# Loads of one DMA queue spread over the chunks of a delta-rule scan, and a head's keys issued one item sooner

## The chip, the cores and the metric

The kernel runs on the 8 cores of one Trainium2 chip. Each core computes two tiles of 128 output rows; no core waits for another. The metric is the device time in microseconds of the slowest core, lower is better.

## What is computed

One decoder block on x of shape (1, 2048, 1024), in float32. The normalised input goes through one wide projection that feeds three causal mixers; their outputs are gated, projected, merged and projected again:

```python
h = rms_norm(x, norm_pre)
proj = einsum('bld,dn->bln', h, w_in)
y_a = gdn_branch(...)         # gated delta rule: conv, l2 norm, chunked scan over a state
y_b = diff_attn_branch(...)   # two softmax maps per head, p = p0 - lam * p1, ALiBi penalty
y_c = short_conv_branch(...)  # b * conv3(c * x_in)
branch_out = einsum('blkw,kwd->blkd', stack(y_a, y_b, y_c), w_branch)
merged = sum(sigmoid(merge_logits) * branch_out)
out = x + rms_norm(merged @ w_out, norm_post)
```

The delta rule walks over the sequence: the state of a chunk is the decayed old state plus keys times new values. The attention has 4 heads; a row of a head needs all earlier keys and values of that head.

## The kernel before

Every program is straight-line code written by hand: each engine has its own list of instructions, and semaphores order the engines. Nothing reorders them. The stages, with the times of the slowest core:

1. Projections that every core needs for the whole sequence (keys and values of both mixers, 16 units named `FULL`), up to about 420 us. Beside them the Gram matrices of 16 chunks and the small inverses are made and stored to memory.
2. The **chunk loop**, `for c in range(TILES + 1)` with 16 chunks of 128 rows, from about 440 to 665 us. TensorE does the chain of small products of the delta rule for all chunks. Between these it computes the **owns**, the 56 projections (`OWNS`) that only the core's own two tiles need, 24 passes of a matmul each for one own. `CHUNK_OWNS[c]` says which owns stand in chunk c, by the counts in `OWN_COUNTS`.
3. The **attention**, 8 items j (head `j // 2`, own tile `j % 2`), with more owns between. Item j+1's scores are computed while item j's probabilities are turned and multiplied with the values. The first index is -1: `att_owns(-1)` are two owns that stand before item 0, and `ATT_COUNTS` gives item 0 one own and the next ones two.
4. Merge and output projection, to the end at 864 us.

**The query work** of the delta rule for the core's own tiles stands in three consecutive chunks: `Q_SQUARES` (ScalarE squares them), `Q_ROWS` (TensorE sums the squares; scaled, decays) and `Q_GRAM` (own queries times own keys `kT_own`, times decays made from `cumB_own`). In the two latter chunks there is one own instead of two, so that the query work fits.

**The loads** of stages 2 and 3 stand in one list on SyncE's queue (SPq in the rows). A waiting load holds back all that stand behind it. In chunk c's part of the list come: for every own o of the chunk, a wait until its matmuls are done and then the weights of own o+4 (`w_slot`, L670); then `load_chunk(c + 2)`, whose DMAs (`vT`, `kT_c`, `low`, `ktok`, and four for `Ts`, L773 to L791) wait for buffers that chunk c+1 sets free; then whatever else has its place there. TensorE opens a chunk with the product of `Ts` and `pairM`, so chunk c+2 can't open before its `Ts` has landed.

The other loads of these stages:

- `kT_own` and `cumB_own`, 256 KB each and one of each for both own tiles, stand in chunk `Q_ROWS - 4`.
- `alibi` (128 x 3072 floats, the distance penalties) is used only by the attention.
- `load_queries(first, end)` fills `q_in` with attention queries of heads first to end-1, two DMAs. `load_keys(h, parts)` fills `k_in[h % 2]`, 1 MB for each of the two parts. `load_values(h)` is 1 MB.
- The place of `k_in1`, the buffer of heads 1 and 3, is used by the delta rule until the chunk loop is over. So head 1's keys can't be loaded before `early_over`, which stands in the last pass of the loop.

The scores of item 2 (`scores(2, 0, ...)`, L1282 in the rows) are the first to use head 1's keys; TensorE waits there for `k_ld[1]` and for `q_rest_ld`. L1305 is the turning of probabilities. L1036 is the helper of the small products in the chunks, and L1030 to L1032 are the three passes of a projection. L1831 and L1834 are helpers of VectorE.

Of the kernel before, what the change touches and what calls it, by code (L numbers as in the profile page):

```python
# [28 lines left out]
P = 128  # L29
# [4 lines left out]
H = BW // P  # L34
R = 512
RB = SEQ // R
TILES = SEQ // P
OWN = SEQ // CORES
OWN_TILES = OWN // P
# [21 lines left out]
COL_SC = COL_ATT + 4 * BW  # L61
# [45 lines left out]
Q_SQUARES, Q_ROWS, Q_GRAM = 11, 12, 13  # L107
OWN_COUNTS = [2] * Q_ROWS + [1, 1, 2, 2, 4]
# [88 lines left out]
def build(nc, x_pieces, x_own, consts_in, vecs_in, w_full, w_ab_in, w_own, alibi_in, a_log, dt_bias, lam_vecs,  # L197
          norm_post, w_branch, w_out, out):
    with ExitStack() as ctx:
# [311 lines left out]
        wb_ld += [(A["alibi_ld"], 16), (A["q_ld"], 32)]  # L511
# [103 lines left out]
        def _(sp):  # L615
# [186 lines left out]
            for c in range(TILES + 1):  # L802
                for o in CHUNK_OWNS[c]:
                    store_own(o - 1)
                    load_own(o + 4)
                    if c == TILES and o == CHUNK_OWNS[c][1]:
                        early_over(sp)
                        load_values(0)
                if c + 2 < TILES:
                    load_chunk(c + 2)  # L810
                if c == Q_ROWS - 4:
                    for t in range(OWN_TILES):
                        own = OWN_SLOTS[t]
                        sp.dma_start(kT_own[t][:, :, :], kv_saved[0:H, :, own * P:(own + 1) * P].rearrange("u p r -> p u r")
                                     ).then_inc(kT_ld[t], 16)
                        sp.dma_start(cumB_own[t][:, :, :], cum_rows[own].partition_broadcast(P)).then_inc(cumB_ld[t], 16)
                if c == Q_GRAM + 1:

                    own_queries_over(sp)
                    all_stored(sp)  # L820
                    load_queries(0, 1, A["q_ld"])
                    load_keys(0, [0])
                if c == TILES - 1:
                    load_keys(0, [1])
                if c == Q_ROWS:
                    sp.dma_start(alibi_all[:, :], alibi_in).then_inc(A["alibi_ld"], 16)
# [27 lines left out]
            for j in range(-1, ITEMS + 1):  # L854
# [11 lines left out]
                if j == -1:  # L866
                    load_queries(1, H, A["q_rest_ld"])
# [3 lines left out]
                if j == 0:  # L871
                    load_keys(1)
# [956 lines left out]
        def _(dve):  # L1829
# [360 lines left out]
            def biased(j, m):  # L2190
                h, t, p = j // OWN_TILES, j % OWN_TILES, j % 2
                groups = item_groups(j)
                if m == 0:

                    dve.wait_ge(A["alibi_ld"], 16)
                    need(dve, A["alibi"], j - 1)
                    if j >= 2:
                        dve.wait_ge(A["turn"], turns_to_probs(j - 2))
# [180 lines left out]
```

## Time and profile before

| | us |
|---|---|
| median of 3 runs | 863.62 |
| all three | 863.62, 940.21, 860.05 |
| the profiled execution | 865.99 |
| span of its slowest core (core 0) | 864.2 |
| spans of all cores | 851.9 to 864.2 |

The span runs from the first to the last instruction of one core; the 1.8 us between it and the execution's time lie outside. The run of 940.21 us was a disturbed one. What the chip did is read from this one profiled execution, whose time is 2.4 us above the median.

### The profile page before, as it was taken

The numbers are of one execution on the slowest core, as the hardware profiler recorded it, in microseconds if no ns is written. First come the engines' busy times: TensorE is split into PE (matmuls) and PEld (weight loads), VectorE is DVE, ScalarE is ACT, GpSimd is POOL, SyncE is SP. The second block draws the span as 40 slices with busy tenths as digits, with TensorE's granted clock in tenths as the row PEclk, the third lists the DMA queues.
The fourth block names the chain that finished last, engine by engine and source line by source line (L and its number), as shares of the span: only waits on it lengthen the run. The fifth ranks groups of instructions, "written<-read, shape, count | busy, mean of one in ns | idle before, by whom it ended". The sixth has DMA issues, their size and how long they took to land.

```text
span 864.2 us, 13459 instructions; the slowest of 8 cores (851.9 to 864.2 us)
## 1 busy us (share of the span) xinstructions
PE 810.3 (94%) x5077; PEld 705.9 (82%) x5077; DVE 499.7 (58%) x910; ACT 345.3 (40%) x671; POOL 360.8 (42%) x221
## 2 busy tenths in 40 slices
PE   4999999999998978999989999989999689999997
PEld 3677888888886867888879999979999588989885
DVE  5893958655322259779643335544634546574894
ACT  5761213111463653400222243233534536556762
POOL 3781110111342432111446665647754546454620
PEclk9999999999999989999999999999999889999999
DMA  7421322124597978451687667686787947835881
GB/s 207 161 98 49 116 80 74 73 75 119 123 238 202 251 213 233 143 149 51 181 231 189 181 178 208 192 192 176 211 220 225 246 142 211 201 104 177 264 285 49
DMA packets 113904, 145.17 MB, mean 168 GB/s; under 512 B 32240, under 2 KB 80560, under 8 KB 110384
## 3 DMA queue, kind: packets, MB, share of 16 engines
q1 hardware_dynamic: 105696, 123.31, 51.4%
q10 hardware_dynamic: 8144, 21.01, 7.0%
q8 instruction: 41, 0.67, 0.3%
q14 instruction: 23, 0.19, 0.1%
HBM read 107.55 MB, written 36.73 MB: 167 GB/s over the span
## 4 chain that ended last, share of the span: by engine, by line
PE 72%; DMA 10%; DVE 9%; SPq 4%; issue 3%; ACT 2%; POOL 0%; DVEq 0%; ACTq 0%
PE bank L1030 17%; PE bank L1031 17%; PE bank L1032 17%; PE bank L1036 9%; DMA low_all<-dec 6%; DVE s_buf L1834 3%; PE bank L1282 2%; PE bank L1070 2%; DVE inv_prod L1831 2%; PE bank L1305 1%; PE bank L1320 1%; PE bank L1257 1%; PE bank L1233 1%; DVE gated L1831 1%; SPq L791 1%
## 5 line engine op out<-in xcount | busy, mean ns | idle before, releaser
L910 POOL TENSOR_TENSOR w_r<-w_slot,w_r 128x1024 fp32r<-128x1024 f32 x68 | 171.3, 2519 | 230.4 <-ACT w_r L1423 227.9
L1030 PE MATMUL bank<-xT_hi,w_r 128*128 128x512 f32 x512 | 205.9, 402 | 11.2 <-DVE xT_lo L1834 9.1
L1031 PE MATMUL bank<-xT_lo,w_r 128*128 128x512 f32 x512 | 201.5, 394 | 0.0
L1032 PE MATMUL bank<-xT_hi,w_r 128*128 128x512 f32 x512 | 201.5, 393 | 0.0
L1423 ACT ACTIVATE w_r<-w_slot 128x1024 fp32r<-128x1024 f32 (+1 forms) x74 | 74.6, 1028 | 156.7 <-DMA w_slot<-w_full 76.3
L1030 PE MATMUL bank<-xo_hi,w_r 128*128 128x256 f32 (+1 forms) x448 | 132.4, 296 | 1.6 <-POOL w_r L910 0.8
L1031 PE MATMUL bank<-xo_lo,w_r 128*128 128x256 f32 (+1 forms) x448 | 127.6, 285 | 0.0
L1032 PE MATMUL bank<-xo_hi,w_r 128*128 128x256 f32 (+1 forms) x448 | 127.3, 284 | 0.0
L1030 PEld LDWEIGHTS bank<-xT_hi,w_r 128*128 128x128 f32 x512 | 97.5, 190 | 34.4 <-DVE xT_lo L1834 10.9
L1032 PEld LDWEIGHTS bank<-xT_hi,w_r 128*128 128x128 f32 x512 | 97.4, 190 | 21.0
L1031 PEld LDWEIGHTS bank<-xT_lo,w_r 128*128 128x128 f32 x512 | 97.5, 190 | 20.5 <-issue 1.0
L1030 PEld LDWEIGHTS bank<-xo_hi,w_r 128*128 128x128 f32 x448 | 85.8, 191 | 3.9 <-POOL w_r L910 1.0
L1031 PEld LDWEIGHTS bank<-xo_lo,w_r 128*128 128x128 f32 x448 | 85.7, 191 | 0.9 <-issue 0.5
L1032 PEld LDWEIGHTS bank<-xo_hi,w_r 128*128 128x128 f32 x448 | 85.8, 192 | 0.0
L1834 DVE SCALAR_TENSOR_TENSOR stage<-raw,vec,stage 128x2048 f32<-128x2048 f32 x24 | 66.7, 2777 | 0.9
L1831 DVE TENSOR_TENSOR inv_prod<-inv_Tt,inv_L 128x2 f32<-128x2 f32 (+45 forms) x122 | 44.9, 408 | 9.9 <-DMA inv_L<-low_all 9.8
L910 POOL TENSOR_TENSOR raw<-raw,stage 128x512 fp32r<-128x512 f32 x16 | 17.5, 1093 | 78.0 <-ACT stage L1423 78.0
L910 POOL TENSOR_TENSOR pairM<-low,consts 128x512 f32<-128x512 f32 x16 | 20.7, 1294 | 67.8 <-DMA ktok<-ktok_all 67.8
L1831 DVE TENSOR_TENSOR state<-state_d,bank 128x512 f32<-128x512 f32 x14 | 9.6, 689 | 64.5 <-PE bank L1036 64.5
L2203 DVE CUSTOM_DVE_ANT_0 s_buf<-bank,alibi 128x512 f32<-128x512 f32 x48 | 31.0, 685 | 21.5 <-PE bank L1282 21.3
L1834 DVE SCALAR_TENSOR_TENSOR xT_lo<-stage,vec,xT_hi 128x512 fp32r<-128x512 f32 x32 | 41.9, 1365 | 1.6 <-ACT xT_hi L1423 1.6
L1831 DVE TENSOR_TENSOR raw<-bank,rs_pre 128x512 f32<-128x512 f32 x36 | 23.8, 685 | 30.0 <-PE bank L1032 25.7
(229 smaller groups left out, 1434.9 us busy)
## 6 DMA issues: line engine op xcount, KB each, us to landing
w_slot<-w_own SPq DMA_DIRECT2D x56, 512.0 KB, 4.9
kv_saved<-stage ACTq DMA_DIRECT2D x8, 1024.0 KB, 4.0
k_in<-k_parts SPq DMA_DIRECT2D x8, 1024.0 KB, 9.9
w_slot<-w_full SPq DMA_DIRECT2D x14, 512.0 KB, 3.8
stage<-x_pieces SPq DMA_DIRECT2D x6, 1024.0 KB, 4.8
wb_raw<-w_branch SPq DMA_DIRECT2D x24, 256.0 KB, 4.9
kT<-kv_saved SPq DMA_DIRECT2D x16, 256.0 KB, 6.2
dec<-cum_rows SPq DMA_DIRECT2D x16, 256.0 KB, 5.5
```

The lines of the kernel that those rows point to most:

```text
L791: sp.dma_start(Ts[p][at, :, at], diag[b, s, c % BATCH].rearrange("t h i j -> i (t h) j")).then_inc(diag_ld[p], 16)
L910: return pool.tensor_tensor(out_, a, b, op)
L1030: pe.matmul(dst, lhs[0], rhs[0], start=first, stop=False)
L1031: pe.matmul(dst, lhs[0], rhs[1], start=False, stop=False)
L1032: return pe.matmul(dst, lhs[1], rhs[0], start=False, stop=last)
L1036: last = pe.matmul(dst[:, h * P:(h + 1) * P], lhs[:, h, :], rhs[:, h, :], start=True, stop=True)
L1070: last = pe.matmul(bank[AB_BANK + rb][0:4 * H, :], w_ab[:, k, :], x[:, k, rb * R:(rb + 1) * R], start=start, stop=stop)
L1282: last = pe.matmul(bank[n % SCORE_BANKS][:, 0:w], q_in[:, h, m, part, t * P:(t + 1) * P].bitcast(F32R), k_in[h % 2][:, m, g * R:g * R + w] ...
L1423: return act.activation(out_, in_, func, **kw)
L1831: return dve.tensor_tensor(out_, a, b, op)
L1834: return dve.scalar_tensor_tensor(out_, a, s, b, op0, op1)
L2203: dve.tensor_tensor_reduce(s_buf[p][:, m, g * R:g * R + w], bank[n % SCORE_BANKS][:, 0:w], alibi[t][:, g * R:g * R + w], 1.0, -3e38, ALU.a ...
```

## The change

- `Q_SQUARES, Q_ROWS, Q_GRAM` go from chunks 11, 12, 13 to 8, 9, 10, and the two chunks with one own go with them.
- `kT_own` is loaded in chunks 2 and 3, one tile in each, and `cumB_own` in chunks 4 and 5; before, all four DMAs stood in chunk 8.
- `alibi` comes in three parts in chunks 6, 7, 8 instead of one DMA in chunk 12; VectorE waits for all three.
- Head 0's queries are loaded in chunk 11, its keys in chunks 12 and 13; before, these were chunks 14, 14 and 15. The waits in front of them move along.
- The queries of the other heads are loaded in chunk 15, behind a new wait of SyncE's queue for the evacuation of one own (`sb` 3); before, they stood at the head of item -1.
- Head 1's keys stand behind the owns of item -1 instead of those of item 0.

```diff
-Q_SQUARES, Q_ROWS, Q_GRAM = 11, 12, 13
-OWN_COUNTS = [2] * Q_ROWS + [1, 1, 2, 2, 4]
+Q_SQUARES, Q_ROWS, Q_GRAM = 8, 9, 10
+OWN_COUNTS = [2] * Q_ROWS + [1, 1] + [2] * (TILES - Q_ROWS - 2) + [4]
+ALIBI_CHUNKS = (6, 7, 8)
...
-                if c == Q_ROWS - 4:
-                    for t in range(OWN_TILES):
-                        own = OWN_SLOTS[t]
-                        sp.dma_start(kT_own[t][:, :, :], kv_saved[0:H, :, own * P:(own + 1) * P].rearrange("u p r -> p u r")
-                                     ).then_inc(kT_ld[t], 16)
-                        sp.dma_start(cumB_own[t][:, :, :], cum_rows[own].partition_broadcast(P)).then_inc(cumB_ld[t], 16)
+                if 2 <= c < 2 + OWN_TILES:
+                    t = c - 2
+                    own = OWN_SLOTS[t]
+                    sp.dma_start(kT_own[t][:, :, :], kv_saved[0:H, :, own * P:(own + 1) * P].rearrange("u p r -> p u r")
+                                 ).then_inc(kT_ld[t], 16)
+                if 4 <= c < 4 + OWN_TILES:
+                    t = c - 4
+                    sp.dma_start(cumB_own[t][:, :, :], cum_rows[OWN_SLOTS[t]].partition_broadcast(P)).then_inc(cumB_ld[t], 16)
+                if c in ALIBI_CHUNKS:
...
+                    sp.dma_start(alibi_all[:, cols], alibi_in[:, cols]).then_inc(A["alibi_ld"], 16)
                 if c == Q_GRAM + 1:
 
                     own_queries_over(sp)
                     all_stored(sp)
                     load_queries(0, 1, A["q_ld"])
+                if c == Q_GRAM + 2:
                     load_keys(0, [0])
+                if c == Q_GRAM + 3:
+                    load_keys(0, [1])
                 if c == TILES - 1:
-                    load_keys(0, [1])
-                if c == Q_ROWS:
-                    sp.dma_start(alibi_all[:, :], alibi_in).then_inc(A["alibi_ld"], 16)
+                    sp.wait_ge(own_evac, OWNS.index(("sb", H - 1, COL_SC + (H - 1) * P)) + 1)
+                    load_queries(1, H, A["q_rest_ld"])
...
-                if j == -1:
-                    load_queries(1, H, A["q_rest_ld"])
                 for o in att_owns(j):
                     store_own(o - 1)
                     load_own(o + 4)
-                if j == 0:
+                if j == -1:
                     load_keys(1)
```

SyncE's queue at the end of chunk 8's part, before: the last loads of chunk 10, the four own loads, two owns' weights and the first load of chunk 11.

```order
L791 DMA Ts0_138<-diag 32x8x32 x4
L814 DMA kT_own0_120<-kv_saved 128x4x128
L816 DMA cumB_own0_122<-cum_rows 128x512
L814 DMA kT_own1_121<-kv_saved 128x4x128
L816 DMA cumB_own1_123<-cum_rows 128x512
L670 DMA w_slot1_76<-w_own 128x1024
L670 DMA w_slot4_79<-w_own 128x1024
L773 DMA vT1_137<-kv_saved 128x4x128
```

The same place after: nothing but a third of `alibi` stands between `Ts` of chunk 10 and the weights.

```order
L792 DMA Ts0_138<-diag 32x8x32 x4
L823 DMA alibi_184<-alibi 128x1024
L671 DMA w_slot1_76<-w_own 128x1024
L774 DMA vT1_137<-kv_saved 128x4x128
```

The four loads went to chunks 2 to 5. In chunk 12's part of the changed list, behind the loads of chunk 14, stands the first half of head 0's keys.

```order
L792 DMA Ts0_138<-diag 32x8x32 x4
L693 DMA k_in0_183<-k_parts 64x2x2048
L671 DMA w_slot5_80<-w_own 128x1024
L671 DMA w_slot0_75<-w_own 128x1024
L774 DMA vT1_137<-kv_saved 128x4x128
```

In the list before, this half stood in chunk 14, behind the last `load_chunk`. The start of the attention before, from the values of head 0 to those of head 1 (`k_in1` is head 1's buffer):

```order
L682 DMA gates<-gate_st0_115 128x256
L670 DMA w_slot0_75<-w_own 128x1024
L687 DMA q_in_175<-q_parts 64x6x512 x2
L682 DMA gates<-gate_st1_116 128x256
L670 DMA w_slot1_76<-w_own 128x1024
L682 DMA gates<-gate_st2_117 128x256
L670 DMA w_slot4_79<-w_own 128x1024
L682 DMA gates<-gate_st3_118 128x256
L670 DMA w_slot5_80<-w_own 128x1024
L692 DMA k_in1_177<-k_parts 64x2x2048 x2
L696 DMA v_in_176<-v_saved 128x2048
```

And after, from the second own of item -1:

```order
L671 DMA w_slot1_76<-w_own 128x1024
L683 DMA gates<-gate_st2_117 128x256
L671 DMA w_slot4_79<-w_own 128x1024
L693 DMA k_in1_177<-k_parts 64x2x2048 x2
L683 DMA gates<-gate_st3_118 128x256
L671 DMA w_slot5_80<-w_own 128x1024
L697 DMA v_in_176<-v_saved 128x2048
```

The two DMAs for `k_in1` passed one own's weights, and the 768 KB pair for `q_in` that stood ahead of them is gone from here; it is now in chunk 15.

## Rows read from the trace of the kernel before

**Rows 1.** All cores: span and mean granted clock.

```profile
core 0: 864.2 us, clock 0.983
...
core 2: 864.1 us, clock 0.981
...
core 6: 860.8 us, clock 0.984
```

**Rows 2.** Page, busy us (share) and instructions of each engine.

```profile
PE 810.3 (94%) x5077; PEld 705.9 (82%) x5077; DVE 499.7 (58%) x910; ACT 345.3 (40%) x671; POOL 360.8 (42%) x221
```

**Rows 3.** Waits of TensorE, core 0: total, times, longest us.

```profile
PE bank L1282 <- issue: 7.9, 1, 7.9
...
PE bank L1305 <- DVE s_buf L1834: 3.0, 4, 2.3
PE bank L1036 <- DMA Ts<-diag: 2.9, 1, 2.9
```

**Rows 4.** Chain of waits, core 4, at the keys of head 1: start, us, what.

```profile
668.01 15.21 DMA k_in<-k_parts
```

**Rows 5.** Windows, core 0: length, PE PEld DVE ACT POOL busy (x), clock, DMA share, GB/s.

```profile
567.00:583.90 16.90, 12.84 (x113) 12.12 (x113) 9.77 (x18) 3.84 (x6) 5.93 (x5) 1.00 0.84 217
583.90:598.20 14.30, 14.27 (x113) 13.84 (x113) 5.21 (x12) 5.93 (x9) 9.18 (x6) 0.88 0.50 137
...
621.20:633.70 12.50, 12.50 (x113) 12.03 (x113) 5.37 (x13) 3.94 (x7) 8.34 (x7) 1.00 0.68 206
...
665.10:685.40 20.30, 17.98 (x121) 15.42 (x119) 15.58 (x34) 10.79 (x15) 11.69 (x6) 0.96 1.00 267
685.40:693.30 7.90, 0.02 (x1) 0.02 (x1) 1.18 (x5) 3.04 (x3) 6.17 (x3) 0.50 1.00 233
693.30:699.00 5.70, 5.69 (x28) 5.31 (x29) 3.81 (x6) 0.00 (x0) 0.00 (x0) 0.63 0.25 101
```

**Rows 6.** Timeline of SyncE's queue, core 0: start, us, line, DMA.

```profile
559.45 1.81 SPq L791 DMA_DIRECT2D Ts<-diag  x4
...
575.85 4.14 SPq L791 DMA_DIRECT2D Ts<-diag  x4
...
615.60 0.45 SPq L826 DMA_DIRECT2D alibi<-alibi  x1
...
673.82 0.33 SPq L670 DMA_DIRECT2D w_slot<-w_own  x1
...
679.30 1.63 SPq L692 DMA_DIRECT2D k_in<-k_parts  x2
```

**Rows 7.** Timeline of VectorE, core 0, chunk 10.

```profile
567.86 1.88 DVE L1831 TENSOR_TENSOR sc_c<-sc_c,sc_x 128x264 f32<-128x264 f32 x1
```

**Rows 8.** Windows, core 2, the same columns: chunk 10, wait for keys, stretch behind.

```profile
566.70:584.50 17.80, 15.86 (x113) 14.98 (x114) 9.72 (x16) 3.81 (x6) 9.86 (x7) 0.81 0.73 200
683.30:692.80 9.50, 0.05 (x1) 0.00 (x0) 1.57 (x7) 3.19 (x4) 6.17 (x3) 0.75 1.00 222
692.80:698.20 5.40, 5.33 (x21) 4.97 (x22) 3.81 (x6) 0.00 (x0) 0.00 (x0) 0.50 0.29 114
```

**Rows 9.** DMA issues of core 0 from 625 to 700 us: count, KB each, median us to landing.

```profile
k_in<-k_parts SPq DMA_DIRECT2D x4, 1024.0 KB, 9.8
...
q_in<-q_parts SPq DMA_DIRECT2D x2, 768.0 KB, 9.6
```

**Rows 10.** Timeline of GpSimd, core 0, behind the scores of item 1.

```profile
688.96 1.97 POOL L1007 TENSOR_SCALAR s_buf<-s_buf,att_small 128x2048 f32<-128x2048 f32 x1 [0.81 <-DVE att_small L1831]
```

**Rows 11.** Timeline of VectorE, core 0, the combining of item 1.

```profile
696.20 2.34 DVE L1834 SCALAR_TENSOR_TENSOR s_buf<-s_buf,att_small 128x2048 f32<-128x2048 f32 x1
```

**Rows 12.** Chain of waits, core 0, behind the scores of item 2.

```profile
699.22 1.78 PE bank L1320 x16
701.01 0.93 PE bank L1282 x4
...
705.27 0.12 PE bank L1030
```

More of the change, by code:

```diff
@@ L510, in build @@
         wb_ld = [(s, 0) for s in sems("wb_ld", 2)] + [(s, 16 * (TILES // 2 + 1)) for s in kT_ld + cumB_ld]
-        wb_ld += [(A["alibi_ld"], 16), (A["q_ld"], 32)]
+        wb_ld += [(A["alibi_ld"], 16 * len(ALIBI_CHUNKS)), (A["q_ld"], 32)]
         gate_ld = [(first_gate_ld[0], 16), (first_gate_ld[1], 0)] + [(s, 16 * TILES // 2) for s in vT_ld]
@@ L810, in _ @@
                     load_chunk(c + 2)
-                if c == Q_ROWS - 4:
-                    for t in range(OWN_TILES):
-                        own = OWN_SLOTS[t]
-                        sp.dma_start(kT_own[t][:, :, :], kv_saved[0:H, :, own * P:(own + 1) * P].rearrange("u p r -> p u r")
-                                     ).then_inc(kT_ld[t], 16)
-                        sp.dma_start(cumB_own[t][:, :, :], cum_rows[own].partition_broadcast(P)).then_inc(cumB_ld[t], 16)
+                if 2 <= c < 2 + OWN_TILES:
[7 more added lines that the diff above has]
+                if c in ALIBI_CHUNKS:
+                    part = ALIBI_W // len(ALIBI_CHUNKS)
+                    cols = slice(ALIBI_CHUNKS.index(c) * part, (ALIBI_CHUNKS.index(c) + 1) * part)
+                    sp.dma_start(alibi_all[:, cols], alibi_in[:, cols]).then_inc(A["alibi_ld"], 16)
                 if c == Q_GRAM + 1:
@@ L2193, in biased @@
                 if m == 0:
-                    dve.wait_ge(A["alibi_ld"], 16)
+                    dve.wait_ge(A["alibi_ld"], 16 * len(ALIBI_CHUNKS))
                     need(dve, A["alibi"], j - 1)
```

## The prediction

> **What bounds the kernel now.** I read the cores first: cores 0 and 2 end together, 3.3 us after the next one, so the time falls only as far as both of them gain [rows 1]. Then the busy line: TensorE is busy 94% of core 0's span [rows 2], so what can be had is its waits and the time it spends at 1.2 GHz instead of 2.4. Its waits name two that the change can reach: 7.9 us before the scores of item 2, and 2.9 us for `Ts` [rows 3]. "issue" in the first is a wait that this core's trace gives no releaser for; core 4 shows which it is: its chain goes through a load of `k_in` that took 15.2 us to land [rows 4]. The windows around both then give what each costs with the clock counted in.
>
> **Term A, chunks 10 and 11.** On core 0 a chunk with two owns takes 12.5 us; chunk 10 took 16.9 and chunk 11 14.3 [rows 5]. That is 31.2 against 25.0, 6.2 us too long. The queue shows a reason: the four loads of 256 KB were issued behind `Ts` of chunk 10, which ended at 561.3; `Ts` of chunk 11 then took 4.1 us to issue where the one before took 1.8, ended at 580.0 and landed so late that TensorE waited 2.9 us [rows 3, 6]. The clock then stood at 0.88 in chunk 11: 14.3 x 0.12 = 1.7 us of work lost. These two, 4.6 us, belong to the burst of loads. The rest, 1.6 us, does not: in chunk 10 VectorE was behind, because the own `sx` 1 stands second in chunk 9 and brings a convolution, whose first product took 1.88 us [rows 7]. The change shifts owns: `sx` 1 becomes the first own of chunk 10, and `sx` 3 becomes the second of chunk 13. So that wait moves to chunk 14 and isn't saved.
>
> Will the burst's cost come back in pieces? Each chunk from 2 to 8 now gets 256 or 512 KB more, behind the last load of chunk c+2. Against a new wait speaks `alibi`, one load of 1.5 MB at 615.6 with `load_chunk(15)` right behind it [rows 6]: chunk 14 took 12.5 us, so chunk 15 opened on time, and the DMA share in it was 0.68 [rows 5]. Pieces of a third of that should hide below the same cover. Head 0's keys in chunks 12 and 13, 1 MB each, are also less than 1.5 MB, though these chunks now have one own's 512 KB more: 1.5 + 0.5 before, 1 + 1 after, the same sum. I take 0 here; if the cover is gone once on a late core, it costs what A cost, 4.6 us.
>
> On core 2 chunk 10 took 17.8 us at a clock of 0.81 and with PE busy for 15.9: 1.9 us idle and 3.4 us lost to the clock [rows 8]. No wait for `Ts` is in it. Its idle time is the `sx` wait alone, and the clock fell behind that. On core 0 the same wait (16.9 - 12.8 busy - 2.9 for `Ts` = 1.2 us) passed at a clock of 1.00 [rows 5], so I count the fall as chance: it may come again in chunk 14, on this core or on none. **A = -4.6 us on core 0, 0 to -3.4 on core 2 (I take -3.4; another core gets the fall).**
>
> **Moved at no cost.** The query work goes three chunks ahead as it is: owns come in threes (`sc`, `sx`, `sb`), so each of its chunks has the same kinds beside it, and the chunks' sum stays. `kT_own` and `cumB_own` are there four or more chunks before their use. The two extra DMA issues cost SyncE some 0.5 us each, as that of `alibi` [rows 6], in a list that mostly waits for TensorE. SyncE's new wait, for own `sb` 3, has the other heads' queries, a gate's store and then `w_slot` loads queued behind it; that own stands in chunk 14, an own or more ahead of the load in chunk 15, so it has been evacuated by then: 0 us.
>
> **Term B, the keys of head 1.** Where they are now: issue at 679.3, behind the weights that wait for item 0's own; TensorE wanted them at 685.4 and got them at 693.3 [rows 5, 6]. From 665.1 to 693.3 the 16 DMA engines were at a share of 1.00. In these 28.2 us they moved 20.3 x 0.267 + 7.9 x 0.233 = 7.26 MB. The pair for `q_in` is 1.57 MB of it (2 x 768 KB) [rows 9], issued at the head of item -1. The change takes this pair out and puts the keys 0.4 us behind the weights loaded at 673.8 [rows 6], so at 674.2, 5.1 us sooner.
>
> When will they land? Two bounds. *By bandwidth alone*: 1.57 of 7.26 MB less in a full queue is 28.2 x 0.216 = 6.1 us sooner, 687.2, and TensorE waits 1.8 us on core 0. On core 2 they landed at 692.8 for 683.3, so 3.4 us of wait would stay [rows 8]. *By the issue*: 674.2 + 0.8 for the first of the two (1.63 for both, [rows 6]) + 9.8, the median landing [rows 9], is 684.8: no wait on core 0, and at most about 1 on core 2, which wants them 2.1 us sooner. I take the latter, since the keys also pass 512 KB of weights and 1 MB of values that stood beside them, and another 1.5 MB less ahead of the keys brings bandwidth and issue together.
>
> What leaves with the wait: 7.9 us idle, and the clock. Core 0 lost 5.7 x 0.37 = 2.1 us behind the wait and 20.3 x 0.04 = 0.8 ahead of it [rows 5]. The latter fall began before 685.4, behind the 2.3 us for `s_buf` [rows 3], which stays, so I let 1.7 us of clock stay and count 1.2. Core 2: 9.5 idle and 5.4 x 0.5 = 2.7 of clock [rows 8].
>
> What is late next: the probabilities of item 1 (L1305). The chain that makes them doesn't wait for the keys: GpSimd scales the second map until 688.96 + 1.97 = 690.9, VectorE combines in 2.34, so 693.3 [rows 10, 11]. TensorE, starting item 2's scores at 685.4, has before it 4 score matmuls (0.93), an own's 24 at 0.12 (2.9), 16 of `weigh` (1.78) and 4 scores (0.93) [rows 12], 6.5 us, and arrives at 691.9. So **1.4 us of a new wait, L1305 for `s_buf`**; a wait of about 1 us for keys would overlap with it, not add. Item 0 has one own only; later items have a second, 2.9 us, so this is once.
>
> B on core 0: -7.9 - 1.2 + 1.4 = **-7.7**. On core 2: -9.5 - 2.7 + 1.4, and 1.7 for a clock fall that stays as on core 0: **-9.1**.
>
> The Trainium skill, "TensorE: Matmul & The Clock Gate", section "Terms", puts the price of the low clock at the throttled time x (1 - K/N). By that the wait itself (7.9 us at a clock of 0.50 [rows 5]) would count 4.0 us more, and B would be about -12. The rows disagree with such a sum: PE was busy 0.02 us in that window, and a low clock costs nothing while nothing runs.
>
> **The sum.** Core 0: 864.2 - 4.6 - 7.7 = 851.9. Core 2: 864.1 - 3.4 - 9.1 = 851.6. Core 6, next, has 860.8 [rows 1]; a term B like core 2's puts it at 851.7, no later. The span falls by 12.3 us, the execution from 865.99 to 853.7. That execution was 2.4 above the median, so I take the 12.3 off the median: **863.62 - 12.3 = 851.3 us**.
>
> **Rivals.**
>
> 1. *The DMA engines are the limit, the sooner issue brings nothing.* For it: a share of 1.00 for 28 us. Keys then come 6.1 us sooner. Core 2: 864.1 - 6.1, and the clock falls again, so 858.0 without A, 854.6 with it. With the drop of chunk 10 repeated the time is 863.62 - 6.1 = **857.5**. Against: most of the bytes ahead of the keys leave. Behind this stands the skill's page "DMA: Bandwidth & Descriptors", "Rules for kernel authors": transfers issued apart still share the same 16 engines; the trace agrees with its share of 1.00.
> 2. *More goes than I count.* Without the long wait the clock doesn't fall at all and item 1's probabilities are not waited for: core 0 -4.6 - 10.8, core 2 -3.4 - 12.2. Span 848.8, time **848.2**; in an execution where cores 0 and 2 are no later than core 6 was [rows 1], 3.3 less, 844.9.
> 3. *The change tips chunks over: slower.* `Ts` of chunk 10 was issued by 561.3 and its chunk opened at 567.0; a few us of delay in any of ten chunks (2 to 8, 11 to 13) makes TensorE wait, at 4.6 us each [rows 3, 5, 6]. It decides from three late chunks on one late core: 3 x 4.6 = 13.8, more than the 12.3 gained. Four give 863.62 - 12.3 + 18.4 = **869.7**. Against: the 1.5 MB of `alibi` at once did not do it.
> 4. *The burst wasn't the cause of A.* Then core 0 keeps it: 864.2 - 7.7 = 856.5, time **855.9**.
>
> **How the numbers follow.** Forecast 0.50, rival 1 0.15, rival 2 0.18, rival 3 0.05, rival 4 0.12. From 845 (rival 2 with luck) to 859 (rival 1 and a run 1.5 above) about 0.85 is held. Two per cent, about what a measurement of this kernel can tell from no change, is 17.3 us, so faster by that means below 846.3: only the far part of rival 2, 0.12. Slower needs more than rival 3's three chunks: 0.03. The rest, 0.85, is within 2%.
>
> **What would show it.** A right: no wait for `Ts` on any core, chunks 8, 11 and 12 at 12.6 us, the query work's 11.5 us chunks now 9 and 10, a wait of 1 to 2 us for `resid` in chunk 14. B right: keys issued some 9 us after item 0's first scores, the wait at L1282 gone or below 2 us, a wait at L1305 of 1 to 2 us behind it. Wrong: a DMA share of 1.00 with keys still 4 us late, or `Ts` waits in chunks 3 to 15. The forecast also fails if another core starts the chunk loop late by chance, as cores 0 and 2 did here.

## The result, and the profile after

| | before | after |
|---|---|---|
| median of 20 runs each | 863.25 us | 857.42 us |
| fastest | 860.05 | 854.13 |
| the profiled execution | 865.99 | 856.74 |
| spans of the cores | 851.9 to 864.2 | 843.4 to 854.9 |

The changed kernel takes 0.993 of the time before, 95% interval 0.9911 to 0.9948: 5.8 us less, inside two per cent. The forecast was 12.3 less. In four experiments below (keys alone, queries alone, chunk loads alone, keys by halves of their columns) cores 4 to 7 ran at a lower clock, the kernel before too, so there only cores 0 to 3 are compared and no ratio is given.

The cores of the changed kernel, for [rows 1] (span, mean granted clock):

```profile
core 0: 843.4 us, clock 0.993
...
core 4: 854.3 us, clock 0.985
...
core 6: 854.9 us, clock 0.985
```

Two cores again end together, but others than before. A table by stage shows where they differ. "Chunk loop" is from the opening of its second chunk to item 0's first scores; "scores" from these to the last score matmul.

| us | before, core 0 | after, core 6 | after, core 4 | mean of 8 before | after |
|---|---|---|---|---|---|
| up to the second chunk | 453.9 | 452.5 | 451.5 | 449.6 | 448.0 |
| chunk loop | 211.1 | 205.8 | 209.3 | 208.0 | 207.0 |
| scores | 110.6 | 106.1 | 105.4 | 111.6 | 105.4 |
| behind them | 88.6 | 90.5 | 88.1 | 88.7 | 88.2 |
| span | 864.2 | 854.9 | 854.3 | | |

So on the mean core the scores give 6.2 us and the chunk loop 1.0. Another 1.6 us lie ahead of the second chunk, where the change has moved nothing, and 0.5 behind the scores. TensorE's busy time, from the page, is what it was in [rows 2], within 1 us:

```profile
PE 809.3 (95%) x5077; PEld 705.7 (83%) x5077; DVE 495.3 (58%) x910; ACT 344.4 (40%) x671; POOL 360.5 (42%) x221
```

The waits of TensorE on core 0, for [rows 3] (lines of TensorE's and VectorE's code are 7 higher, those of the loads 1):

```profile
PE bank L1289 <- DMA k_in<-k_parts: 5.5, 1, 5.5
...
PE bank L1312 <- ACT probsT L1430: 1.5, 4, 0.4
...
PE bank L1312 <- DVE s_buf L1841: 1.1, 3, 0.6
```

The wait for `Ts` is gone, on every core of this trace. The longest wait for `s_buf`, 2.3 us before, is 0.6. The wait for head 1's keys is still there, 5.5 us of the 7.9, and this trace names its releaser. SyncE's queue on core 0, for [rows 6]:

```profile
630.29 1.25 SPq L688 DMA_DIRECT2D q_in<-q_parts  x2
...
658.95 0.33 SPq L671 DMA_DIRECT2D w_slot<-w_own  x1
659.33 1.24 SPq L693 DMA_DIRECT2D k_in<-k_parts  x2
```

Item 0's first scores stand at 650.1, so the keys are issued 9.2 us behind them, where it was 14.3. Windows of core 0, for [rows 5] (length, busy time of PE, PEld, DVE, ACT, POOL, clock, DMA share, GB/s): chunk 14; from the first scores to the keys' issue; to TensorE's arrival at item 2's scores; the wait; the stretch behind.

```profile
605.50:618.80 13.30, 12.81 (x115) 12.16 (x113) 8.27 (x16) 3.73 (x6) 8.03 (x6) 1.00 0.99 257
650.10:659.30 9.20, 9.20 (x71) 8.50 (x70) 7.11 (x15) 5.17 (x8) 8.60 (x4) 1.00 0.51 169
659.30:668.30 9.00, 8.35 (x53) 6.69 (x51) 6.08 (x19) 4.99 (x9) 3.99 (x3) 1.00 0.91 222
668.30:673.80 5.50, 0.05 (x2) 0.05 (x1) 1.56 (x7) 3.25 (x4) 3.51 (x2) 0.75 1.00 267
673.80:679.50 5.70, 5.70 (x29) 5.32 (x30) 3.82 (x6) 0.00 (x0) 2.69 (x2) 0.65 0.44 176
```

Two things are to be seen. Ahead of the keys' issue the DMA engines are half idle now (0.51, where they stood at 1.00). And still the keys take as long as before once issued. The view of the tile `k_in` on core 0 has both, from issue to landing, for the two DMAs of the pair; first before, then after:

```profile
DMA to landing us min/median/max: 8.9/11.1/13.3
```

```profile
DMA to landing us min/median/max: 8.6/11.1/13.7
```

TensorE needs both DMAs. The first lands after 8.6 us, the second after 13.7. On the eight cores the second lands 13.9 to 15.9 us behind the first's issue before and 14.4 to 15.0 after, so it comes 4.5 to 6.9 us sooner, 5.8 on the mean core, for an issue 5.1 to 5.6 us sooner. The queries that have left the queue ahead of the keys can hardly have sped up the keys' own transfer, since in the kernel before they had landed by then. The pair for `q_in` on core 0, its issue and its times to landing:

```profile
665.55 1.25 SPq L687 DMA_DIRECT2D q_in<-q_parts  x2
```

```profile
DMA to landing us min/median/max: 8.1/9.6/11.1
```

It had landed by 677.3, 2.0 us ahead of the keys' issue at 679.3. The median of 9.8 in [rows 9], which the prediction used, is one over first and second DMAs alike, and over head 0's keys too. Behind item 0's first scores the keys are there at 23.7 us instead of 28.2, and TensorE comes for them at 18.2 instead of 20.4: 7.9 - 4.5 + 2.2 = 5.6 us of wait; 5.5 were measured.

Why does TensorE come sooner? VectorE's combining of item 0 (the operation of [rows 11], half as wide) took 2.95 us on core 0 before, beside a weight product of GpSimd, on the two engines:

```profile
680.21 2.95 DVE L1834 SCALAR_TENSOR_TENSOR s_buf<-s_buf,att_small 128x1024 f32<-128x1024 f32 x1
```

```profile
679.70 2.37 POOL L910 TENSOR_TENSOR w_r<-w_slot,w_r 128x1024 fp32r<-128x1024 f32 x1 [3.48 <-ACT w_r L1423]
```

After, with the pair for `q_in` gone from ahead of them, the weights land sooner. GpSimd is done before VectorE begins, and the same operation takes 1.27:

```profile
665.33 1.27 DVE L1841 SCALAR_TENSOR_TENSOR s_buf<-s_buf,att_small 128x1024 f32<-128x1024 f32 x1
```

```profile
661.52 2.39 POOL L917 TENSOR_TENSOR w_r<-w_slot,w_r 128x1024 fp32r<-128x1024 f32 x1 [0.41 <-ACT w_r L1430]
```

What counts is which of the two engines begins first. On core 4 of the kernel before, with the pair still ahead, VectorE began 0.14 us ahead of GpSimd, and it was GpSimd's product that took longer:

```profile
668.29 1.27 DVE L1834 SCALAR_TENSOR_TENSOR s_buf<-s_buf,att_small 128x1024 f32<-128x1024 f32 x1
```

```profile
668.43 3.38 POOL L910 TENSOR_TENSOR w_r<-w_slot,w_r 128x1024 fp32r<-128x1024 f32 x1 [4.04 <-ACT w_r L1423]
```

Cores 4, 6 and 7 waited only 0.6 to 0.7 us for `s_buf` there, came for the keys at 18.2 to 18.7 us and waited 12 us for them. So TensorE comes 1.3 to 2.5 us sooner on the other five cores, and on these hardly.

In chunk 14 the second own `sx` brings the wait for `resid` that chunk 10 had. It is 0.5 to 2.3 us on the eight cores. On core 4 the clock falls behind it, and the chunk takes 16.6 us instead of 12.5 (windows of chunks 13 and 14):

```profile
600.20:612.90 12.70, 12.70 (x114) 12.17 (x113) 5.40 (x12) 3.73 (x6) 5.92 (x5) 1.00 0.85 202
612.90:629.50 16.60, 14.26 (x112) 13.57 (x112) 10.08 (x16) 3.72 (x6) 11.71 (x7) 0.90 1.01 244
```

VectorE's timeline there, for [rows 7], and GpSimd's. The convolution's operations run beside two weight products, and `resid` stands behind them:

```profile
613.71 1.15 DVE L1838 TENSOR_TENSOR sc_c<-sc_c,sc_x 128x264 f32<-128x264 f32 x1
614.90 2.35 DVE L1895 TENSOR_SCALAR sc_y<-sc_c,vec 128x256 f32<-128x256 f32 x1
617.29 2.32 DVE L1841 SCALAR_TENSOR_TENSOR sc_y<-sc_c,vec,sc_y 128x256 f32<-128x256 f32 x2
...
620.25 1.12 DVE L1841 SCALAR_TENSOR_TENSOR resid<-bank,ab_exp,v_beta 128x128 f32<-128x128 f32 x4
```

```profile
612.22 4.88 POOL L917 TENSOR_TENSOR w_r<-w_slot,w_r 128x1024 fp32r<-128x1024 f32 x2
```

What was open after this: how much of the gain each part brings; whether a sooner landing of the keys brings the rest, or another wait stands right behind; and whether the four loads in one burst, or their neighbour `sx`, cost the time in chunks 10 and 11.

### The profile page after: what moved, and what is told of

Its sections match the earlier page's. It is cut to its first block, busy times and chain, and to the rows that moved or that the text cites. A ratio compares the mean times of both kernels' runs of the same rounds, so it can differ in the third digit from the quotient of the medians.

```text
span 854.9 us, 13461 instructions; the slowest of 8 cores (843.4 to 854.9 us)
## 1 busy us (share of the span) xinstructions
PE 809.3 (95%) x5077; PEld 705.7 (83%) x5077; DVE 495.3 (58%) x910; ACT 344.4 (40%) x671; POOL 360.5 (42%) x221
## 4 chain that ended last, share of the span: by engine, by line
PE 73%; DMA 13%; DVE 7%; SPq 3%; issue 2%; ACT 2%; POOL 0%; DVEq 0%; ACTq 0%
PE bank L1037 18%; PE bank L1038 17%; PE bank L1039 17%; PE bank L1043 9%; DMA low_all<-dec 7%; DVE s_buf L1841 2%; DMA stage<-x_pieces 2%; DMA k_in<-k_parts 2%; PE bank L1289 2%; PE bank L1077 1%; DVE xT_lo L1841 1%; PE bank L1327 1%; PE bank L1312 1%; DVE inv_prod L1838 1%; PE bank L1264 1%
## 5 line engine op out<-in xcount | busy, mean ns | idle before, releaser
L917 POOL TENSOR_TENSOR raw<-raw,stage 128x512 fp32r<-128x512 f32 x16 | 17.6, 1101 | 80.8 <-ACT stage L1430 80.8
```

What stands on the lines that cost most here:

```text
L917: return pool.tensor_tensor(out_, a, b, op)
```

## Experiments on the parts

**Keys alone.** The kernel before, with head 1's keys one item sooner, and nothing else.

```diff
-                if j == 0:
+                if j == -1:
                     load_keys(1)
```

> The kernel before with one edit: head 1's keys stand behind the owns of item -1; the other heads' queries stay ahead of them, at the head of item -1. Measure: the mean over the 8 cores of the time from item 0's first scores to the last scores, 111.6 us before and 105.4 after the whole change, and the wait at the scores of item 2, 10.2 us before and 5.7 after (means). Theory 1 (the pair of key loads needs some 14 us from issue to landing, by its own rate): the sooner issue is the whole gain, 106 to 107 us in this stretch, a wait of 3 to 6 us. Theory 2 (the bytes ahead in the queues set the landing, as my forecast's bandwidth bound has it): with 1.57 MB of queries still ahead only 2 to 3 us come, 109 us and a wait of 7 to 8.

Measured on cores 0 to 3: the scores took 111.0, 109.3, 108.3 and 108.8 us, 1.8 less than before on the mean of these cores. The keys were issued at 9.2 us and TensorE still waited 8.5 to 9.5 us. Core 2, the tile `k_in`:

```profile
DMA to landing us min/median/max: 13.6/15.6/17.5
```

The pair for `q_in` was issued 8.7 us ahead of the keys, and they take 17.5 us to land instead of 13.7. Of 5.1 us sooner in issue 1.8 are left at the landing, on the mean of the four cores. That is the second theory's size for the stretch, 109 us, with a wait longer than it said. TensorE's wait for `s_buf` was 0.6 to 0.7 us here too, with the queries where they were.

**Queries alone.** The kernel before, with the other heads' queries in chunk 15 behind the new wait.

```diff
+                    sp.wait_ge(own_evac, OWNS.index(("sb", H - 1, COL_SC + (H - 1) * P)) + 1)
+                    load_queries(1, H, A["q_rest_ld"])
...
-                if j == -1:
-                    load_queries(1, H, A["q_rest_ld"])
```

> The kernel before with one edit: the other heads' queries are loaded in chunk 15, behind head 0's last keys and the new wait; head 1's keys stay behind item 0's own. Theory 1 (keys take 14 us of their own): the keys land at the same distance from item 0's scores, 28 us, and the stretch stays at 111 to 112 us; the 2.3 us wait for the probabilities of item 0 goes, because the weights of the owns land sooner and GpSimd is out of VectorE's way, but the wait for keys grows by as much, to 10 to 12 on all cores. Theory 2 (backlog): landing 6 us sooner, stretch near 106.

Measured: more than either theory had. The scores took 112.2, 118.8, 115.0 and 115.4 us, 4 more than before, and the mean span of cores 0 to 3 over all executions was 863.5 us, against 861.6 before. Chunk 15 holds head 0's queries and half its keys already; the weights behind them land late, TensorE waits 1.5 to 3.7 us for them at item 0's own, and head 1's keys are issued at 17.2 to 19.5 us, 3 to 5 later than before. The prediction's "moved at no cost" doesn't hold for this move by itself.

**Chunk loads alone.** The changed kernel with queries and keys where they were before.

```diff
-                    sp.wait_ge(own_evac, OWNS.index(("sb", H - 1, COL_SC + (H - 1) * P)) + 1)
-                    load_queries(1, H, A["q_rest_ld"])
...
+                if j == -1:
+                    load_queries(1, H, A["q_rest_ld"])
...
-                if j == -1:
+                if j == 0:
                     load_keys(1)
```

> The changed kernel with its last two edits undone: queries of the other heads at the head of item -1 and head 1's keys behind item 0's own, as before; the chunk loop's part of the change stays. If the chunk part takes the burst's cost away (4.6 us on the worst core) the mean from chunk 10 to chunk 12 falls from 28.0 us to 23.0 + 2 x 0 (the query work's chunks are here now) and the ratio is 0.995 to 0.998; the wait behind the sx own comes in chunk 14 instead, with a fall of the clock on 1 to 3 cores. The rival: the chunk part gives nothing for the slowest core, since the moved sx wait costs what the burst did: ratio 0.998 to 1.001. The stretch of the scores stays at 111 to 112 us in both.

Measured: chunks 10 and 11 took 24.1 us together on cores 0 to 3 (11.5 + 12.6), chunk 14 took 13.3, 16.3, 13.7 and 13.7. The way from the second chunk to the scores was 206.0, 210.1, 206.4 and 206.4 us, the scores 111.6 to 114.5. What the chunk loop gains at chunks 10 and 11 one of these cores gives back at chunk 14.

The same kernel was run once more, on the same chip as the next two and the last kernel below; the mean clock of its cores there was 0.95 to 0.97.

> The chunk loop's part alone: query work in chunks 8 to 10, own keys, decays and alibi in pieces, head 0's loads in 11 to 13; the queries of the other heads and head 1's keys as before. The term as predicted gives -4.6 us on core 0 and -3.4 on core 2, about 0.995 of before. My account after the result (the Ts wait goes, but the wait behind own sx moves to chunk 14, where it brings a clock fall on some cores) gives the slowest core -1.8 us from the second chunk to item 0's scores, the mean core -1.0, and nothing behind them: 0.998. Chunks 10 and 11 together 24.1 us on every core, chunk 14 13.2 to 16.6, item 2's scores waiting 9 to 12 us for keys, 111 to 113 us from item 0's first scores to the last.

Measured: **0.9995 of before, interval 0.9971 to 1.0018**. No gain can be told, as the rival of the first expectation had it. Chunk 14 took 13.2 to 17.6 us, the scores 112.2 on the mean core.

**Queries and keys together.** The kernel before with both moves, the chunk loop's loads left as they were.

```diff
+                    sp.wait_ge(own_evac, OWNS.index(("sb", H - 1, COL_SC + (H - 1) * P)) + 1)
+                    load_queries(1, H, A["q_rest_ld"])
...
-                if j == -1:
-                    load_queries(1, H, A["q_rest_ld"])
...
-                if j == 0:
+                if j == -1:
                     load_keys(1)
```

> Queries of the other heads in chunk 15 and head 1's keys behind the owns of item -1; all loads of the chunk loop and the query work as before, so head 0's queries and keys also stand in chunks 14 and 15. If the parts are independent, the stretch from item 0's first scores to the last takes 105.4 us as in the changed kernel (before 111.6), the time is 6 us lower, 0.993. The rival: the queries need the room that part A makes in chunks 14 and 15; then the weights of item 0's owns are late as in the kernel that moved the queries alone (gaps of 1.5 to 3.7 us at 1 us), the keys are issued 11 us or later behind item 0's first scores, the stretch takes 107 to 110 us, ratio 0.996 to 0.999. Chunks 10 and 11 as before, 26 to 31 us.

Measured: **0.9972, interval 0.9948 to 0.9995**. The scores took 109.3 us on the mean core, TensorE waited 1.0 to 3.2 us for own weights, and the keys were issued at 11.6 to 15.0 us. The rival held. The timeline of TensorE on core 1, with the wait in brackets, and the window of core 1 from chunk 15 to the scores:

```profile
663.79 0.39 PE L1030 MATMUL bank<-xo_hi,w_r 128*128 128x256 f32 x1 [2.76 <-POOL w_r L910]
```

```profile
628.60:659.90 31.30, 31.08 (x261) 29.62 (x261) 9.43 (x22) 8.74 (x13) 15.45 (x8) 1.00 0.97 235
```

And the same window of the changed kernel on core 0:

```profile
618.80:650.10 31.30, 31.08 (x261) 29.62 (x261) 10.63 (x24) 11.96 (x17) 16.07 (x9) 1.00 0.75 215
```

The DMA engines are at 0.97 against 0.75. The room that makes the difference comes with the chunk loop's part, most likely because head 0's loads have gone to chunks 11 to 13; these weren't moved by themselves.

**The changed kernel again**, as a control on this chip.

> The changed kernel itself, as a control beside the others: 0.993 of before; item 2's scores wait 5.5 to 6 us for keys, 105.4 us from item 0's first scores to the last, chunk 14 between 13 and 16.6 us.

Measured: **0.9906, interval 0.988 to 0.9933**; the scores 105.7 us on the mean core, chunk 14 between 13.2 and 18.2 (core 4, with 6.8 us at half clock). So the parts give 0.0005 and 0.0028 by themselves and 0.0094 together. The difference, 0.0061 of 878.9 us, is 5.4 us (give or take 3.7, from the three intervals). So a part of the change's gain of 8.3 us, and by the middle values most of it, belongs to neither part alone.

This execution also has a loss that the first one lacked. In chunk 7, two chunks behind the piece in chunk 5, five of the eight cores wait 0.5 to 1.9 us for `resid` or `Ts`, and the chunk takes up to 14.2 us. VectorE on core 4 there:

```profile
541.11 0.43 DVE L1841 SCALAR_TENSOR_TENSOR qa_x<-bank,rs_own 128x256 f32<-128x256 f32 x1 [4.66 <-DMA q_parts<-qa_hi]
```

## Experiments on what stands behind the keys

**Keys sooner still**: head 1's keys at the head of item -1.

```diff
+                if j == -1:
+                    load_keys(1)
                 for o in att_owns(j):
                     store_own(o - 1)
                     load_own(o + 4)
-                if j == -1:
-                    load_keys(1)
```

> The changed kernel with head 1's keys at the head of item -1, ahead of its two owns: 9 us sooner than in the change, right behind head 0's values. Theory 1 (with nothing large ahead the pair needs 14 us from issue): landing 15 us behind item 0's first scores, needed at 18.2, so the wait of 5.7 us goes; then the combining of item 1 ends late (GpSimd and VectorE) and TensorE waits 2 to 4 us there, as when the keys were cut by columns. Stretch of the scores 103 to 104 us against 105.5. Theory 2 (the bytes ahead set it: head 0's values, 1 MB, and the weights are now ahead or beside it): landing 20 us behind the scores, a wait of 2 us left, and the weights of the owns of item -1 may come late, which costs 1 to 3 us at their matmuls.

Measured: 0.9932, interval 0.9888 to 0.9977, the same as the change. The wait for keys is gone on all cores. In its place TensorE waits for item 1's probabilities, 4.4 to 5.1 us, 25 to 27 us behind the first scores, and on three cores 0.7 to 2.0 us for ScalarE's copies of values (`v_rows`), which stand behind weights that land later beside the keys. The waits of core 2, then VectorE's and GpSimd's timelines:

```profile
PE bank L1312 <- DVE s_buf L1841: 6.1, 4, 5.0
```

```profile
686.07 4.42 DVE L1841 SCALAR_TENSOR_TENSOR s_buf<-s_buf,att_small 128x2048 f32<-128x2048 f32 x1 [0.55 <-POOL s_buf L1014]
```

```profile
686.01 6.71 POOL L917 TENSOR_TENSOR w_r<-w_slot,w_r 128x1024 fp32r<-128x1024 f32 x2
```

The combining takes 4.42 us where [rows 11] has 2.34, beside two weight products that take 3.36 each instead of 2.4. This is the wait that the prediction put at 1.4 us, with the undisturbed duration. The scores' stretch is 105.2 us on the mean core, against 105.4: one wait has taken the other's place.

**Keys by halves of their columns**: four DMAs of 512 KB instead of two of 1 MB, first both parts of the first half; TensorE waits for the second half only at the second group of scores.

```diff
-                for part in parts:
-                    sp.dma_start(k_in[h % 2][part * QK_DIM:(part + 1) * QK_DIM, :, :], k_parts[part, h].rearrange(
-                        "(m c) r -> c m r", m=MAPS)).then_inc(k_ld[h % 2], 16)
+                for half in range(2):
+                    cols = slice(half * SEQ // 2, (half + 1) * SEQ // 2)
+                    for part in parts:
+                        sp.dma_start(k_in[h % 2][part * QK_DIM:(part + 1) * QK_DIM, :, cols], k_parts[part, h, :, cols].rearrange(
+                            "(m c) r -> c m r", m=MAPS)).then_inc((k_ld, k_late)[half][h % 2], 16)
...
+                if t == 1 and m == 0 and groups[0] == 0:
+                    pe.wait_ge(k_late[h % 2], 16 + 32 * (h // 2 + 1))
```

> The changed kernel with the keys of every head cut by columns: first the 1024 columns that the first own tile's scores read, of both parts, then the other 1024, which only the second tile needs and waits for; same bytes, four DMAs of 512 KB for two of 1 MB, same place in the queue. Theory 1 (the keys' own transfer sets the landing, some 7 us for each MB): the first half is there 6 to 7 us sooner, the wait of 5.7 us for the scores of item 2 falls below 1 us, the stretch of the scores is 99 to 101 us instead of 105.4, the kernel 4 to 6 us faster than the changed one. Theory 2 (a fixed delay or what stands ahead sets it): 2 us or less. A rival on the other side: twice the DMAs of half the row length are slower, and the wait grows.

Measured on cores 0 to 3: no wait for keys; 3.2 to 3.6 us for item 1's probabilities; the scores took 104.9, 103.7, 103.8 and 102.4 us, where these cores of the changed kernel took 104.6 to 106.1: 1.8 less on the mean, not the 4 to 6 of the first theory. TensorE doesn't need all of the keys at once, so the landing needn't be sooner, only in another order.

**By columns, and a second own in item 0**, for which item 5 has one less. It gives TensorE work while the probabilities are made, and spreads the weight products.

```diff
-ATT_COUNTS = [2, 1, 2, 2, 2, 2, 2, 2, 1, 1]
+ATT_COUNTS = [2, 2, 2, 2, 2, 2, 1, 2, 1, 1]
```

> The changed kernel with keys cut by columns, and one own moved from item 5 to item 0, which had one where the others have two. Theory (what is late behind the keys is the combining of item 1: GpSimd's scaling, then VectorE beside GpSimd's weights; an own of 2.9 us ahead of the scores of item 2 covers it): the wait at L1305 falls from 3.6 to 0 to 1 us, the clock doesn't fall, the stretch of the scores is 99 to 101 us against 103.7 with the columns alone and 105.5 of the change. Rival: item 5 with one own now waits as item 0 did, and the stretch stays at 103.

Measured: **0.984 of before, interval 0.979 to 0.989**; the scores took 100.0 us on the mean core. The interval comes from three executions and lies on both sides of two per cent. There is no wait for keys; item 0's probabilities are waited for, 2.7 us on seven cores. Item 1's aren't waited for on five cores; on two it is 0.5 and 0.7 us, on one 2.3. The waits and VectorE's combining of items 0 and 1 on core 2:

```profile
PE bank L1316 <- DVE s_buf L1845: 2.7, 1, 2.7
```

```profile
667.05 3.37 DVE L1845 SCALAR_TENSOR_TENSOR s_buf<-s_buf,att_small 128x1024 f32<-128x1024 f32 x1
...
678.04 2.35 DVE L1845 SCALAR_TENSOR_TENSOR s_buf<-s_buf,att_small 128x2048 f32<-128x2048 f32 x1 [0.38 <-POOL s_buf L1016]
```

Now item 1's combining takes 2.35 us again and item 0's is the one that is slowed. The second own alone, without the columns, wasn't run.

## Experiments on chunks 10, 11 and 14

**The burst in chunk 5**: the changed kernel with its four loads of 256 KB together again, but away from `sx`.

```diff
-                if 2 <= c < 2 + OWN_TILES:
-                    t = c - 2
...
-                if 4 <= c < 4 + OWN_TILES:
-                    t = c - 4
...
+                if c == 5:
+                    for t in range(OWN_TILES):
```

> The changed kernel with the four own loads of 256 KB together again, in chunk 5, where no sx own stands near. If the burst causes the wait for Ts (my term A), chunk 7 or 8 opens 1 to 5 us late on some of the cores and the mean of chunks 5 to 9 is 1 to 3 us longer than the changed kernel's; if it was the burst together with VectorE's lateness behind the sx own (which also holds back buffers and so the loads of the next chunk), nothing is late here: 12.55 us a chunk on every core.

Measured: 1.0019 of before, interval 0.998 to 1.0058, so some 8 us more than the change. One chunk, 7, takes 19.2 to 25.4 us instead of 12.6, on every core. The rows of core 0: window, SyncE's queue, VectorE, GpSimd.

```profile
525.00:546.30 21.30, 15.94 (x115) 15.07 (x113) 5.56 (x15) 5.71 (x8) 9.17 (x6) 0.76 0.79 224
```

```profile
519.99 0.51 SPq L817 DMA_DIRECT2D cumB_own<-cum_rows  x1
520.53 0.55 SPq L679 DMA_DIRECT2D q_parts<-qa_hi  x1
...
528.09 4.90 SPq L781 DMA_DIRECT2D low<-low_all  x1
```

```profile
533.51 0.42 DVE L1839 SCALAR_TENSOR_TENSOR qa_x<-bank,rs_own 128x256 f32<-128x256 f32 x1 [7.99 <-DMA q_parts<-qa_hi]
```

```profile
540.84 1.28 POOL L915 TENSOR_TENSOR pairM<-low,consts 128x512 f32<-128x512 f32 x1 [11.98 <-DMA ktok<-ktok_all]
```

Here it isn't `Ts` that is late. Right behind the burst stands a store of the previous own's queries; VectorE may not overwrite their buffer before it has landed, and waits 8.0 us, with `v_beta` and `resid` of the chunk behind it. TensorE stands idle for 21.3 - 15.9 = 5.4 us, and the clock of the chunk is 0.76. So the burst costs time without `sx`, and what it costs depends on what is queued behind it. The wait of 4.66 us for the same store in the changed kernel, above, is the small form of this: a single load in chunk 5 isn't always hidden either.

**`sx` first**: the changed kernel with one gate own put ahead of `sc` 3, so that `sx` 3 is the first own of chunk 14, behind `resid`.

```diff
+OWNS.insert([o[:2] for o in OWNS].index(("sc", H - 1)), OWNS.pop([o[:2] for o in OWNS].index(("gate", 0))))
```

> The changed kernel with the first gate's own put ahead of the last short-conv three, so that sx 3 is the first own of chunk 14 and not the second of chunk 13; the same owns in all. Theory 1 (VectorE's convolution behind a second own, slowed by GpSimd's work on the next weights, makes the wait for resid): the wait of 0.5 to 2.3 us in chunk 14 and the clock falls behind it go on all cores, chunks 13 and 14 take 12.55 each, 0.7 to 4 us less, 1 to 2 us off the slowest core's time. Rival: what makes it is the keys' transfer in chunks 12 and 13; then the wait stays.

Measured: 0.9904, interval 0.9878 to 0.993. Chunk 14 takes 12.6 us on six cores and 14.0 on two, with a wait of 1.4 us for `Ts` there; there is no wait for `resid` in it. On core 4, VectorE's convolution now stands behind `resid` and beside nothing:

```profile
619.01 0.35 DVE L1896 TENSOR_SCALAR sc_y<-sc_c,vec 128x256 f32<-128x256 f32 x1
619.40 1.00 DVE L1842 SCALAR_TENSOR_TENSOR sc_y<-sc_c,vec,sc_y 128x256 f32<-128x256 f32 x2
```

It took 2.35 and 2.32 us in the same place of the changed kernel. The chunk loop is 206.2 us on the mean core against 207.0. The ratio can't be told from the change's, whose two intervals it meets; that `sx` made the wait in chunk 14 is shown by its rows, that removing it shortens the kernel is not.

**The three together**: the changed kernel with the edits of the last run of the section before (columns, second own in item 0) and of `sx` first.

> The changed kernel with three edits: own gate 0 ahead of sc 3, so that sx doesn't stand in chunk 13 as the second own; two owns in item 0 and one in item 5; head 1's and all other keys loaded by halves of their columns, the second half waited for at the second score group. If each gives what it gave alone, the scores' stretch takes 100 us (105.4 in the changed kernel), chunk 14 takes 12.6 us on most cores (1 to 3 us less on the slowest), and the time is 0.982 of before, about 848. If the three share one gain (the clock), it is not below 0.985. If the order of owns brings back the Ts wait of 1.4 us seen on two cores, chunk 14 takes 14 there.

Measured: **0.9854, interval 0.9832 to 0.9876**, beside 0.9906 for the change on the same chip, 4.6 us less. The scores took 101.3 us on the mean core and chunk 14 12.6 to 14.8; the wait for `Ts` that came with the order of owns is there on six cores (0.4 to 2.1 us). It beats both kernels; whether `sx` first adds to the two other edits stays open, since 0.984 was measured without it on another chip.

## Why the prediction was half right

The time fell, and lies in the range; the size was twice what was measured. Rival 1's time, 857.5, is the one measured, but by luck: its 6.1 us rest on the bytes of the pair for `q_in`, which had landed before the keys were issued. By the prediction's own steps:

- **Term B, landing of the keys: failed.** "By the issue ... 9.8, the median landing" gave no wait on core 0; it was 5.5. The step took a median over single DMAs where the wait is for the later of a pair: 13.7 us after issue, and 13.3 before. The bound "by bandwidth alone" was nearer: it has the keys 6.1 us sooner, measured were 4.5 on core 0 and 5.8 on the mean core. But its reason doesn't hold either, since nothing of that pair was left in the queue at the keys' issue. What set the landing is mostly the keys' own transfer, with a DMA share of 0.91 and 1.00. The Trainium skill's page "DMA: Bandwidth & Descriptors", section "Rules for kernel authors", says that two transfers to disjoint halves of the partitions serialize, since both use the same 16 engines; the trace agrees, the pair's second half landing 5.1 us behind the first.
- **Term B, TensorE's arrival: failed.** "The 2.3 us for `s_buf`, which stays" fell to 0.6, since GpSimd's product no longer lies beside VectorE's combining. TensorE arrived 2.2 us sooner on core 0, and all of that went into the wait for keys.
- **Term B, the new wait: hidden.** L1305's 1.4 us isn't seen in the changed kernel, because the keys are later still. With the keys there it is 4.4 to 5.1: the place was right, but the duration taken, 2.34, was one beside an idle GpSimd. With the keys at the head of item -1 the stretch stays at 105 us. With the keys by columns, which also ends their wait, it is 103.7 on cores 0 to 3, 7.5 less than before, so there term B's size is nearly reached.
- Term B in all: -7.7 and -9.1 were said, on cores 0 and 2 -5.2 each was measured, on the mean core -6.2.
- **Term A: right on its cores, mis-sized for the slowest.** No wait for `Ts`, the named chunk lengths and the wait for `resid` in chunk 14 came as said. Cores 0 and 2 gained 5.0 and 4.2 us in the chunk loop. But "another core gets the fall" was written down and then not put into the sum: cores 1 and 4 went from 206.5 and 206.4 to 208.7 and 209.3. With that the slowest chunk loop is 1.8 us shorter, not 4.6, and alone the part brings nothing that can be measured. "I take 0 here", for the pieces, held in this trace but not in the next one of the same kernel, where chunk 7 is up to 1.6 us too long.
- **"Moved at no cost": right only for all parts at once.** The queries alone in chunk 15 cost 4 us of the scores' stretch. The prediction priced each move against a trace in which the other moves hadn't been made, and added; but 5.4 us (give or take 3.7) of what was measured are the parts' interplay.
- **The step from the span to the median: failed.** The slowest span fell by 864.2 - 854.9 = 9.3 us, against 12.3 said, and 1.4 of it lie ahead of the second chunk. The medians fell by 5.8 only. The execution of the profile before was 2.7 us above the median of its 20 runs, that of after 0.7 below: 9.3 - 2.7 - 0.7 is 5.9. The prediction knew the first of them and took the whole saving off the median. The loss counted was that of two cores in a late execution (31.2 and 30.4 us in chunks 10 and 11, the mean core 28.0). In the three other traces with the old chunk loop no core took longer than 30.8 us there, and the slowest core of queries and keys together took 29.2.
- Rival 2 did not come. Rival 3 came only in small, in chunk 7 of the second trace, with up to 1.6 us instead of 4.6. The burst in chunk 5 shows its mechanism in full: one crowded place costs up to 12.8 us in one chunk. Rival 4 (the burst isn't the cause) is refuted for the burst as such by the same run. That the burst alone made the wait for `Ts` in chunk 11 isn't shown: away from `sx` it made another wait, and with `sx` first there is a wait for `Ts` at the end of chunk 14 without these four loads.
- The clock: the wait for keys stands at 0.75 and cost nothing itself; the 5.7 us behind it at 0.65 lost 2.0. The prediction let 1.7 us of clock stay.

## What to carry to other kernels

Of a load in several DMAs read the last one's landing, not the median of a group, and ask for the order in which its parts are used: loading by halves in that order removed a wait that an issue 5 us sooner did not. Price a move on the queue with the other moves made, since a place may be free only because of them. And take a loss on the slowest core of one profile as a sample: here the median fell by less than that core's losses promised.

## What the runs showed of the hardware

A DMA share of 1.00 says little of the rate. The slices of core 0 of the kernel before, from 674 to 700 us (GB/s), show 202 in most slices while the keys flow, to 64 partitions, and up to 429 right behind their landing at 693.3, when the rest of the values and weights comes, to 128:

```profile
GB/s 198 191 233 362 348 407 429 364 194 104 252 416 347 277 239 202 202 202 202 202 252 202 202 202 202 202 202 240 328 429 403 306 47 0 0 0 0 0 0 0
```

The Trainium skill has this on the page "SBUF — State Buffer", section "Door 1: The DMA port swizzle (why `[64,N]` ≈ `[32,N]`)": the rate goes by how many of 16 ports a transfer's partitions reach, and partitions 0 to 63, as 64 to 127, reach half. The trace agrees, with 202 of 429. By an estimate from these rows, 2 MB of keys at 202 GB/s are 10.4 us, which no sooner issue shortens.

VectorE and GpSimd take turns rather than share. In the kernel with the keys sooner still, the first weight product began at 686.01 and VectorE's combining at 686.07. If each ran alone, 2.4 and 2.34 us one behind the other, VectorE would be done at 690.8; it was at 690.5. GpSimd's second product then ended 2.2 us behind it. Where VectorE began first, on core 4 of the kernel before, its 1.27 us were undisturbed and GpSimd's product took 3.38. The same page, section "SBUF: two separate sides", calls it an exclusive lock held for the whole instruction; these rows agree. The small operations of the convolution lose most for their size, 2.35 against 0.35 us in chunk 14. Three times here (item 0's combining, item 1's, the convolution) an operation's time was set by a DMA or an own that moved its neighbour.
